# Two-layer hybrid backbone on 8 cores: where layer 1's shift/scale is computed, and LayerNorm and transposes in one loop

## The chip, the cores and the metric

The kernel runs on 8 cores of one Trainium2 chip. Each core takes two context sequences of 256 tokens and one latent sequence of 1024 tokens, 1536 tokens in all; the cores don't talk to each other, and all read the same weights. The metric is the device time of the slowest core in microseconds.

## What is computed

The model width is 1024. Each of two layers takes `cond` (one vector for context, one for latent tokens) and the tokens `x`:

```python
def adaln(cond, w, b):
    m = (jax.nn.silu(cond) @ w + b)[:, None, :]
    return jnp.split(m, 3, axis=-1)

def even_layer(x, cond, h0f, h0b, p):              # layer 0
    shift, scale, gate = adaln(cond, p["ada_w"], p["ada_b"])
    h = x * (1 + scale) + shift
    proj = h @ p["w_in"]
    ya, hf, hb = ssd_mixer(proj[..., :A_IN], h0f, h0b, p)
    yb = conformer_conv_mixer(proj[..., A_IN:], p)
    y = jnp.concatenate([ya, yb], axis=-1) @ p["w_out"]
    x = layer_norm(ALPHA * x + gate * y, p["ln_g"], p["ln_b"])
    return x, hf, hb

def odd_layer(x, cond, p):                         # layer 1
    shift, scale, gate = adaln(cond, p["ada_w"], p["ada_b"])
    h = x * (1 + scale) + shift
    y = chunk_gmlp_mixer(h @ p["w_in"], p) @ p["w_out"]
    return layer_norm(ALPHA * x + gate * y, p["ln_g"], p["ln_b"])
```

`ada_w` is 1024 x 3072: columns 0 to 2047 give shift and scale, the last 1024 the gate. `ssd_mixer` is a Mamba-2 scan in both directions over chunks of 128 tokens, in four channel groups. `layer_norm` is over the 1024 features of a token. What matters here is the end of layer 0 (scan, output projection, LayerNorm) and the start of layer 1 (its adaLN, and `h`, transposed so that features lie on partitions).

## The kernel before

**Names.** All SBUF is one tensor, `arena`, cut up by hand. `resid` holds the tokens in float32 as 12 chunks (tiles) of 128 tokens x 1024. `hT` is the modulated input of a layer in bfloat16, transposed: 8 blocks of 128 features x 1536 tokens. `modT` and `opsc` hold shift and scale of the present layer, `gate_b` its gate. There are eight PSUM banks: `pbank()` hands out banks 0 to 6 in turn, and bank 7 (`ps7`) is used for adaLN's shift/scale sums and for one product at the start of the scan. There are two weight slots, `wslot[0]` and `wslot[1]`, each for 1024 rows x 512 columns in bfloat16; `load_w` takes them in turn, and its transfers go through the POOL queue and turn float32 into bfloat16.

**Order.** The kernel is written as one sequence of calls `E(engine, function, reads, writes)`. Each call is appended to the instruction stream of its engine, and every engine runs its stream in that order. The helper derives semaphore waits from the names in `reads` and `writes`, between engines and also within one, except on PE: a write waits for the last write and for all reads of the same name since, and a read of a PSUM bank counts as a write. `phase()` is a barrier over all five engines, after which the scratch part of the arena is used anew; `kb.barrier(("pe", "act", "dve"))` is one that leaves POOL and SP out.

**Stages.** First, the tokens, adaLN 0 (shift/scale before the transposes, gate after them), the transposes. Then the convolution branch and the first half of layer 0's output projection. Then the scan, for g = 0 to 3: a barrier; two loads into the two slots, `S1` (x, B and C columns) and `S2` (z columns); the projections and short convolutions, which read `S1`; a second barrier; a backward pass with `z_pair`, which reads `S2`; and a forward pass of 14 calls of `p2_step`, in which ACT, PE and DVE hand each other small products for one chunk after another. After g = 1 and g = 3 an output projection of two groups is added to `resid`. Then, after a `phase()`, come three calls in this order: `adaln(1)`, `deepnorm_ln(0)`, `transposes()`. Another `phase()`, and layer 1's projections follow.

**`adaln(L)`** loads six blocks of 512 columns, one `load_w` each. Blocks 0 to 3 are shift and scale: 32 matmuls per block, with the weights as the stationary side and two columns (context, latent) moving. Blocks 4 and 5 are the gate: 16 matmuls of 512 columns per block, with a stationary tile `bcl` in which silu(cond) is spread over 128 columns. With six loads and two slots, block n + 2 can be loaded when PE has read block n. The additions of the bias, which write `modT`, `opsc` and `gate_b`, are returned in a list (`dfr`), for the caller to emit later.

**`deepnorm_ln(0)`** takes, for all 12 chunks, two statistics passes on ACT (Copy and Square, each with an accumulated sum); then, once for all chunks, the mean, variance and reciprocal root as 128 x 12 tiles on DVE and ACT; then, for all 12 chunks, one normalizing pass on ACT and a multiplication and an addition on DVE. Two `tmp` buffers are used in turn.

**`transposes()`** takes, for each tile and each half of its features, four float32 transposes on PE into one bank, and four copies from that bank to `hT` which apply scale and shift: those with even j on DVE, those with odd j on ACT. All eight copies of a tile write the same name `("hT", t)`.

All instructions are emitted from one helper line, so the profile shows them as L112 (the engines) and L128 (the transfers); they are told apart by shape and time.

Of the kernel before, what the change touches and what calls it, by code (L numbers as in the profile page):

```python
# [10 lines left out]
ALU = mybir.AluOpType  # L11
AF = mybir.ActivationFunctionType
AX = mybir.AxisListType

D = 1024
NT = 12
# [211 lines left out]
def build_nc():  # L228
# [17 lines left out]
    with ExitStack() as es:  # L246
        kb = KB(nc, es)
        arena_t = es.enter_context(nc.sbuf_tensor("arena", [128, NW], F32))
        A = Arena(arena_t, NW)
# [10 lines left out]
        def E(eng, f, r=(), w=()):  # L260
            return kb.emit(eng, f, reads=r, writes=w)
# [26 lines left out]
        def rowb(name, a=0, b=None):  # L288
            o, n = RWL[name]
            if b is None:  # L290
                b = n
            return rows_d[0:1, o + a:o + b].broadcast_to([128, b - a])
# [39 lines left out]
        def adaln(L, do_phase=True, part="ab"):  # L332
            deferred = []
            if do_phase:
                phase()
            if "a" in part:
                bcl = [[A.bf(128) for r in range(2)] for k in range(8)]
                adabg = A.f32(1024)
                ada_bufs[L] = (bcl, adabg)
                kb.dma("sp", "adabg", adabg, rowb("adab%dg" % L), writes=["adabg"])  # L340
                E("act", lambda e: e.activation(sc32, P("condT"), AF.Silu), ["pp"], ["sc32"])
                E("dve", lambda e: e.tensor_copy(scb, sc32), ["sc32"], ["scb"])
                for k in range(8):
                    for r in range(2):
                        E("dve", lambda e, k=k, r=r: e.tensor_scalar(bcl[k][r], cb16["ones"], sc32[:, 2 * k + r:2 * k + r + 1], None, ALU.mult),
                          ["sc32"] + C16, [("bcl", k, r)])
            bcl, adabg = ada_bufs[L]
            scbv = scb.rearrange("p (k r) -> p k r", r=2)
            for blk in (range(6) if part == "ab" else (range(4) if part == "a" else range(4, 6))):
                slot, wn = load_w([(ada_d[L][:, blk * 512:(blk + 1) * 512], 0, 0)])  # L350
                if blk < 4:
                    for j in range(4):
                        jj = blk * 4 + j

                        def f(e, slot=slot, j=j, jj=jj):
                            for k in range(8):
                                ins = e.matmul(ps[7][:, jj * 2:jj * 2 + 2], slot[:, k, j * 128:(j + 1) * 128], scbv[:, k, :],
                                               start=(k == 0), stop=(k == 7))
                            return ins
                        E("pe", f, wn + ["scb"], ["ps7"])  # L360
                else:
                    nh = blk - 4
                    for r in range(2):
                        b = pbank()

                        def f(e, slot=slot, r=r, b=b):
                            for k in range(8):
                                ins = e.matmul(ps[b], bcl[k][r], slot[:, k, :], start=(k == 0), stop=(k == 7))
                            return ins
                        E("pe", f, wn + [("bcl", k, r) for k in range(8)], [("ps", b)])  # L370
                        deferred.append(lambda r=r, b=b, nh=nh: E("dve", lambda e: e.tensor_tensor(gate_b[:, r, nh * 512:(nh + 1) * 512], ps[b], adabg[:, nh * 512:(nh + 1) * 512], ALU.add),
                                                                    [("ps", b), "adabg"], [("gate", r)]))
                if blk == 3:
                    def _mod():
                        E("dve", lambda e: e.tensor_tensor(modT, ps[7][:, 0:32].rearrange("p (j r) -> p j r", r=2),
                                                           P("adab%dT" % L).unsqueeze(2).broadcast_to([128, 16, 2]), ALU.add),
                          ["ps7", "pp"], ["modT"])
                        E("dve", lambda e: e.tensor_scalar(opsc, modT[:, 8:16, :], 1.0, None, ALU.add), ["modT"], ["opsc"])
                    deferred.append(_mod)
            return deferred  # L380
# [32 lines left out]
        def transposes(tiles=range(NT)):  # L413
            for t in tiles:
                r = cond_of(t)
                for half in range(2):
                    b = pbank()

                    def f(e, t=t, half=half, b=b):
                        for j in range(4):  # L420
                            k = half * 4 + j
                            ins = e.transpose(ps[b][:, j * 128:(j + 1) * 128], resid[:, t, k * 128:(k + 1) * 128], P("ident"))
                        return ins
                    E("pe", f, [("res", t), "pp"], [("ps", b)])
                    for j in range(4):
                        k = half * 4 + j
                        if j % 2 == 0:
                            E("dve", lambda e, t=t, k=k, j=j, b=b, r=r: e.tensor_scalar(
                                hT[:, k, t * 128:(t + 1) * 128], ps[b][:, j * 128:(j + 1) * 128],
                                opsc[:, k, r:r + 1], modT[:, k, r:r + 1], ALU.mult, ALU.add),  # L430
                              [("ps", b), "opsc", "modT"], [("hT", t)])
                        else:
                            E("act", lambda e, t=t, k=k, j=j, b=b, r=r: e.activation(
                                hT[:, k, t * 128:(t + 1) * 128], ps[b][:, j * 128:(j + 1) * 128], AF.Identity,
                                bias=modT[:, k, r:r + 1], scale=opsc[:, k, r:r + 1]),
                              [("ps", b), "opsc", "modT"], [("hT", t)])
# [6 lines left out]
        def outproj_partial(lhs_fn, lhs_res_fn, nkt, w_d, row0, first, tmp):  # L443
            for nh in range(2):
                parts = []
                done = 0
                slots = []
                while done < nkt:
                    n = min(8, nkt - done)
                    slot, wn = load_w([(w_d[row0 + done * 128:row0 + (done + n) * 128, nh * 512:(nh + 1) * 512], 0, 0)])  # L450
                    slots.append((slot, wn, done, n))
                    done += n
                for c in range(NT):
                    r = cond_of(c)
                    b = pbank()

                    def f(e, c=c, b=b, slots=slots):
                        i = 0
                        for slot, wn, k0, n in slots:
                            for kk in range(n):  # L460
                                ins = e.matmul(ps[b], lhs_fn(k0 + kk, c), slot[:, kk, :], start=(i == 0), stop=(i == nkt - 1))
                                i += 1
                        return ins
                    rd = []
                    for slot, wn, k0, n in slots:
                        rd += wn
                    E("pe", f, rd + lhs_res_fn(c), [("ps", b)])
                    tv, tn = tmp[c % 2]
                    E("dve", lambda e, b=b, r=r, nh=nh: e.tensor_tensor(tv, ps[b], gate_b[:, r, nh * 512:(nh + 1) * 512], ALU.mult),
                      [("ps", b), ("gate", r)], [tn])  # L470
                    rs = resid[:, c, nh * 512:(nh + 1) * 512]
                    if first:
                        E("dve", lambda e, rs=rs: e.scalar_tensor_tensor(rs, rs, ALPHA, tv, ALU.mult, ALU.add), [tn, ("res", c)], [("res", c)])
                    else:
                        E("dve", lambda e, rs=rs: e.tensor_tensor(rs, rs, tv, ALU.add), [tn, ("res", c)], [("res", c)])

        def deepnorm_ln(L, do_phase=True):
            if do_phase:
# [32 lines left out]
        def _body():  # L511
# [172 lines left out]
            def v464(ap):  # L684
                return ap.rearrange("p (r q) -> p r q", r=4)

            for g in range(4):
                kb.barrier(("pe", "act", "dve"))
                for q_ in range(2):
# [290 lines left out]
                          [("ps", bt)], [("yaT", cC)])  # L980

                n2 = len(order2)
                for step in range(n2 + 2):
                    p2_step(step)
                if g % 2 == 1:
                    outproj_partial(lambda kt, c: yaT[:, kt, c * 128:(c + 1) * 128], lambda c: [("yaT", c)], 4, wout0, (g - 1) * 256, False, optmp)

            phase()
            dfr = adaln(1, do_phase=False)
            deepnorm_ln(0, do_phase=False)  # L990
            for d_ in dfr:
                d_()
            transposes()
            phase()
            V = A.bf(NT * 2048).rearrange("p (c g d) -> p c g d", c=NT, g=16)
            Kt = A.f32(2048).rearrange("p (g i) -> p g i", g=16)
# [191 lines left out]
```

How the kernel before makes its waits and increments, by code:

```python
                def body(e):  # L157
                    for waits, fn, inc in self.streams[ename]:
                        for sk, val in waits:
                            e.wait_ge(self.semh(sk), val)
                        if fn is not None:
                            ins = fn(e)
                            ins.then_inc(self.semh(inc[0]), inc[1])
```

## Time and profile before

| | us |
|---|---|
| median of 2 runs | 2042.6 (2012.28 and 2072.91) |
| the profiled execution | 2009.15 |
| its span, slowest core | 2007.5 |
| the eight cores | 1992.4 to 2007.5 |
| PE busy | 1301.5 (65%) |
| DVE busy | 1107.0 (55%) |
| ACT busy | 639.6 (32%) |
| POOL busy | 103.6 (5%) |

The page of the profile describes one execution, on its slowest core. The span runs from the first to the last instruction of that core. A timeline row gives the start in us, the length in us, the engine, its source line, the operation, the tiles written and read with their shapes, the number of instructions merged in the row, and in brackets the idle time of the engine before the row and what ended it. The scan is the stretch from 560 to 1374 us, with group 2's forward pass from about 1101 to 1199; the last output projection of layer 0 ends at 1416, and layer 1's projections begin at about 1540.

### The profile page before, as it was taken

The numbers are of one execution on the slowest core, as the hardware profiler recorded it, in microseconds if no ns is written. First come the engines' busy times: TensorE is split into PE (matmuls) and PEld (weight loads), VectorE is DVE, ScalarE is ACT, GpSimd is POOL, SyncE is SP. The second block draws the span as 40 slices with busy tenths as digits, with TensorE's granted clock in tenths as the row PEclk, the third lists the DMA queues.
The fourth block names the chain that finished last, engine by engine and source line by source line (L and its number), as shares of the span: only waits on it lengthen the run. The fifth ranks groups of instructions, "written<-read, shape, count | busy, mean of one in ns | idle before, by whom it ended". The sixth has DMA issues, their size and how long they took to land.

```text
span 2007.5 us, 20775 instructions; the slowest of 8 cores (1992.4 to 2007.5 us)
## 1 busy us (share of the span) xinstructions
PE 1301.5 (65%) x6400; PEld 655.8 (33%) x6400; DVE 1107.0 (55%) x1878; ACT 639.6 (32%) x1444; POOL 103.6 (5%) x127
## 2 busy tenths in 40 slices
PE   0487878843579655755775667557143979998660
PEld 0333434411246322432333224323022424443320
DVE  3567787844551378247834782578373345554225
ACT  1310001123303355435323554452643551110025
POOL 2010100000010000000000000000000011110000
PEclk9698998976777787877787779778565999998885
DMA  7651221200030210010123100100813223443203
GB/s 114 164 47 16 26 23 16 42 0 0 0 37 1 29 20 4 11 19 9 13 24 34 15 3 14 19 6 1 130 28 74 42 28 37 48 48 53 42 22 125
DMA packets 124891, 69.48 MB, mean 35 GB/s; under 512 B 89200, under 2 KB 120560, under 8 KB 124656
## 3 DMA queue, kind: packets, MB, share of 16 engines
q0 software_dynamic: 114224, 53.22, 21.3%
q1 hardware_dynamic: 10560, 14.95, 2.4%
q8 instruction: 53, 0.87, 0.2%
q14 instruction: 54, 0.44, 0.1%
HBM read 106.70 MB, written 8.39 MB: 57 GB/s over the span
## 4 chain that ended last, share of the span: by engine, by line
PE 39%; DVE 30%; ACT 13%; issue 10%; DMA 6%; DVEq 1%; ACTq 0%; POOL 0%; SPq 0%; POOLq 0%
PE ps L112 39%; DVE arena L112 30%; ACT arena L112 12%; DMA arena<-win 2%; DMA arena<-wout 1%; DMA arena<-xin 1%; DVEq L160 1%; ACT L112 1%; DMA arena<-h0b 0%; DMA arena<-h0f 0%; DMA hfo<-arena 0%; DMA hbo<-arena 0%; DMA arena<-rows 0%; ACTq L160 0%; POOL arena L128 0%
## 5 line engine op out<-in xcount | busy, mean ns | idle before, releaser
L112 PE MATMUL ps<-arena 128*128 128x512 bf16 (+8 forms) x6400 | 1301.5, 366 | 638.7 <-DVE arena L112 378.0
L112 PEld LDWEIGHTS ps<-arena 128*128 128x128 bf16 (+1 forms) x6400 | 655.8, 119 | 1284.0 <-issue 896.8
L112 DVE TENSOR_TENSOR arena<-arena 128x512 f32<-128x512 f32 (+6 forms) x821 | 467.3, 601 | 173.5 <-ACT arena L112 136.3
L112 ACT ACTIVATE arena<-ps 128x512 f32<-128x512 f32 (+5 forms) x540 | 272.1, 516 | 782.0 <-PE ps L112 691.6
L112 ACT ACTIVATE arena<-arena 128x256 bf16<-128x256 f32 (+5 forms) x387 | 211.6, 548 | 343.9 <-DVE arena L112 285.1
L112 DVE SCALAR_TENSOR_TENSOR arena<-arena 128x1596 f32<-128x1596 bf16 (+4 forms) x202 | 231.5, 1146 | 49.1 <-ACT arena L112 33.5
L112 DVE TENSOR_TENSOR arena<-ps,arena 128x512 f32<-128x512 f32 (+2 forms) x251 | 145.2, 580 | 165.6 <-PE ps L112 97.9
L112 ACT ACTIVATE arena<-ps,arena 128x64 f32<-128x64 f32 (+3 forms) x352 | 138.9, 400 | 123.1 <-DVE arena L112 86.8
L128 POOL DMA_DIRECT2D arena<-win x88 | 77.5, 883 | 1014.8 <-PE ps L112 881.9
L112 DVE COPY arena<-ps 128x512 bf16<-128x512 bf16 (+1 forms) x44 | 18.7, 426 | 175.6 <-PE ps L112 173.1
L112 DVE SCALAR_TENSOR_TENSOR arena<-ps,arena 128x512 f32<-128x512 f32 (+2 forms) x99 | 63.5, 641 | 45.1 <-PE ps L112 36.5
L112 DVE TENSOR_TENSOR arena<-arena,ps 128x512 bf16<-128x512 f32 x96 | 65.5, 683 | 16.7 <-ACT arena L112 12.3
L112 DVE TENSOR_SCALAR arena<-arena 128x128 bf16<-128x128 bf16 (+6 forms) x94 | 35.3, 431 | 69.3 <-ACT arena L112 65.9
L112 DVE TENSOR_REDUCE arena<-ps 128x1 f32<-128x512 f32 x48 | 33.2, 692 | 66.6 <-ACT arena L112 66.6
L112 DVE TENSOR_SCALAR arena<-ps,arena 128x128 bf16<-128x128 f32 x96 | 37.4, 407 | 50.2 <-ACT arena L112 49.0
L112 ACT ACT_TABLE_LOAD x21 | 26.9, 1283 | 111.7 <-DVE arena L112 53.1
L112 DVE SCALAR_TENSOR_TENSOR arena<-arena,ps 128x256 bf16<-128x256 f32 (+1 forms) x32 | 17.8, 557 | 52.8 <-ACT arena L112 51.9
L128 POOL DMA_DIRECT2D arena<-wout x10 | 8.4, 842 | 480.9 <-PE ps L112 480.9
L112 DVE MEMSET arena<- 128x2 f32 (+5 forms) x82 | 21.3, 261 | 13.4 <-PE ps L112 5.9
L128 POOL DMA_DIRECT2D arena<-ada x12 | 10.7, 890 | 208.8 <-DVE arena L112 134.5
L112 ACT ACTIVATION_READ_ACCUMULATOR arena<-arena 128x1 f32 x96 | 17.9, 186 | 0.0
L112 ACT ACTIVATION_READ_ACCUMULATOR arena<-ps 128x1 f32 x48 | 9.3, 194 | 0.0
(9 smaller groups left out, 10.9 us busy)
## 6 DMA issues: line engine op xcount, KB each, us to landing
arena<-win POOLq DMA_DIRECT2D x80, 256.0 KB, 4.6
arena<-ada POOLq DMA_DIRECT2D x12, 1024.0 KB, 15.1
arena<-xin POOLq DMA_DIRECT2D x12, 512.0 KB, 24.4
arena<-wout POOLq DMA_DIRECT2D x6, 1024.0 KB, 9.7
yout<-arena SPq DMA_DIRECT2D x12, 512.0 KB, 2.7
arena<-win POOLq DMA_DIRECT2D x4, 1024.0 KB, 11.7
arena<-rows SPq DMA_DIRECT2D x6, 512.0 KB, 6.6
arena<-wout POOLq DMA_DIRECT2D x4, 512.0 KB, 5.4
```

What stands on the lines that cost most here:

```text
L112: ins = getattr(e, name)(*a, **k)
L128: return e.dma_start(out=out, in_=in_)
L160: e.wait_ge(self.semh(sk), val)
```

## The change

The diff does two things.

First, a new part `"A"` of `adaln(1)` is emitted inside the scan, in group 2, after the backward pass and ahead of the first `p2_step`: the four loads of blocks 0 to 3 and their matmuls into bank 7. It takes the `scb` (silu(cond) in bfloat16) that adaLN 0 left. Its deferred additions (`modT`, `opsc`) are emitted after the `phase()` that ends the scan. Part `"b"`, at the old place, makes `bcl` and takes the two gate blocks.

Second, `deepnorm_ln(0)` and `transposes()` give way to one loop over the 12 chunks. `ln_chunk(c)` does all the LayerNorm of one chunk, with statistics as 128 x 1 columns. After chunk c, from c = 4 on, the transposes and copies of tile c - 4 are emitted; those of tiles 8 to 11 come after the loop. The gate additions are emitted after chunk 3. Layer 1's own LayerNorm at the end of the kernel is left as it was.

```diff
@@ in adaln(L, do_phase=True, part="ab")
-            if "a" in part:
+            if part == "A":
+                ada_bufs[L] = (None, None)
+            if ("a" in part) or (part == "b" and L not in ada_bufs) or (part == "b" and ada_bufs[L][0] is None):
                 bcl = [[A.bf(128) for r in range(2)] for k in range(8)]
                 adabg = A.f32(1024)
                 ada_bufs[L] = (bcl, adabg)
...
-            for blk in (range(6) if part == "ab" else (range(4) if part == "a" else range(4, 6))):
+            for blk in (range(6) if part == "ab" else (range(4) if part in ("a", "A") else range(4, 6))):
                 slot, wn = load_w([(ada_d[L][:, blk * 512:(blk + 1) * 512], 0, 0)])
...
+        def deepnorm_pc(L):
+            lng = A.f32(1024)
+            lnb = A.f32(1024)
+            tmp = [A.f32(1024), A.f32(1024)]
+            st = A.f32(NT * 8).rearrange("p (c k) -> p c k", k=8)
+            kb.dma("sp", "lng", lng, rowb("lng%d" % L), writes=["lng"])
+            kb.dma("sp", "lnb", lnb, rowb("lnb%d" % L), writes=["lnb"])
+            E("dve", lambda e: e.memset(st, 0.0), [], [("lnst", c) for c in range(NT)])
+
+            def ln_chunk(c):
+                q = c % 2
+                sn = ("lnst", c)
+                E("act", lambda e: e.activation(tmp[q], resid[:, c, :], AF.Copy, accum_out=st[:, c, 0:1]), [("res", c), sn], [("lntmp", q), sn])
+                E("act", lambda e: e.activation(tmp[q], resid[:, c, :], AF.Square, accum_out=st[:, c, 1:2]), [("res", c), sn], [("lntmp", q), sn])
+                E("dve", lambda e: e.tensor_scalar(st[:, c, 2:3], st[:, c, 0:1], 1.0 / D, None, ALU.mult), [sn], [sn])
+                E("dve", lambda e: e.tensor_tensor(st[:, c, 3:4], st[:, c, 2:3], st[:, c, 2:3], ALU.mult), [sn], [sn])
+                E("dve", lambda e: e.scalar_tensor_tensor(st[:, c, 4:5], st[:, c, 1:2], 1.0 / D, st[:, c, 3:4], ALU.mult, ALU.subtract), [sn], [sn])
+                E("act", lambda e: e.activation(st[:, c, 4:5], st[:, c, 4:5], AF.Ln, bias=pp_eps_ln), [sn, "eps"], [sn])
+                E("act", lambda e: e.activation(st[:, c, 4:5], st[:, c, 4:5], AF.Exp, scale=-0.5), [sn], [sn])
+                E("dve", lambda e: e.scalar_tensor_tensor(st[:, c, 5:6], st[:, c, 2:3], -1.0, st[:, c, 4:5], ALU.mult, ALU.mult), [sn], [sn])
+                E("act", lambda e: e.activation(tmp[q], resid[:, c, :], AF.Identity, bias=st[:, c, 5:6], scale=st[:, c, 4:5]),
+                  [("res", c), sn], [("lntmp", q)])
+                E("dve", lambda e: e.tensor_tensor(tmp[q], tmp[q], lng, ALU.mult), [("lntmp", q), "lng"], [("lntmp", q)])
+                E("dve", lambda e: e.tensor_tensor(resid[:, c, :], tmp[q], lnb, ALU.add), [("lntmp", q), "lnb"], [("res", c)])
+            return ln_chunk
...
+            ada1_dfr = []
             for g in range(4):
...
+                if g == 2:
+                    ada1_dfr.extend(adaln(1, do_phase=False, part="A"))
                 for step in range(n2 + 2):
                     p2_step(step)
...
             phase()
-            dfr = adaln(1, do_phase=False)
-            deepnorm_ln(0, do_phase=False)
-            for d_ in dfr:
+            for d_ in ada1_dfr:
                 d_()
-            transposes()
+            dfr = adaln(1, do_phase=False, part="b")
+            lnc0 = deepnorm_pc(0)
+            LAG = 4
+            for c in range(NT):
+                lnc0(c)
+                if c == LAG - 1:
+                    for d_ in dfr:
+                        d_()
+                if c >= LAG:
+                    transposes([c - LAG])
+            for t in range(NT - LAG, NT):
+                transposes([t])
             phase()
```

## Rows read from the trace of the kernel before

**Rows 1.** Stretches: start:end, length, busy us (instructions) by engine, granted clock, DMA share.

```profile
core 0: us, PE busy (x) PEld busy (x) DVE busy (x) ACT busy (x) POOL busy (x), PEclk, DMA share, GB/s
...
1416.00:1530.00 114.00, 35.74 (x256) 23.42 (x256) 53.55 (x102) 65.33 (x113) 5.25 (x6) 0.56 0.45 70
```

**Rows 2.** Chain of waits from 1416 to 1530 us, shares by line.

```profile
by line: ACT arena L112 41.9%; DVE arena L112 33.0%; issue 21.4%; ACT L112 2.3%; DVEq L160 1.1%; ACTq L160 0.8%; POOLq L160 0.1%
```

**Rows 3.** Timeline of the LayerNorm: statistics, small arithmetic, first normalizing pass.

```profile
1420.98 1.06 ACT L112 ACTIVATE arena<-arena 128x1024 f32<-128x1024 f32 x1 [3.15 <-DVE arena L112]
...
1423.18 0.19 ACT L112 ACTIVATION_READ_ACCUMULATOR arena<-arena 128x1 f32 x1
...
1448.54 0.19 ACT L112 ACTIVATION_READ_ACCUMULATOR arena<-arena 128x1 f32 x1
...
1449.64 1.28 ACT L112 ACT_TABLE_LOAD   x1 [0.92 <-DVE arena L112]
1450.94 0.61 ACT L112 ACTIVATE arena<-arena 128x12 f32<-128x12 f32 x2
...
1451.93 2.38 ACT L112 ACTIVATE arena<-arena 128x1024 f32<-128x1024 f32 x2 [0.38 <-DVE arena L112]
...
1453.34 1.23 DVE L112 TENSOR_TENSOR arena<-arena 128x1024 f32<-128x1024 f32 x1 [1.51 <-ACT arena L112]
1454.74 28.36 DVE L112 TENSOR_TENSOR arena<-arena 128x1024 f32<-128x1024 f32 x23 [0.17 <-DVE arena L112]
```

**Rows 4.** Timeline of adaLN's additions and the transposes' copies, first and last.

```profile
1483.02 0.18 DVE L112 TENSOR_TENSOR arena<-ps,arena 128x32 f32<-128x32 f32 x1
...
1483.48 2.48 DVE L112 TENSOR_TENSOR arena<-ps,arena 128x512 f32<-128x512 f32 x4
...
1485.88 0.40 DVE L112 TENSOR_SCALAR arena<-ps,arena 128x128 bf16<-128x128 f32 x1
1486.38 0.46 ACT L112 ACTIVATE arena<-ps,arena 128x128 bf16<-128x128 f32 x1 [6.87 <-DVE arena L112]
...
1489.58 0.81 ACT L112 ACTIVATE arena<-ps,arena 128x128 bf16<-128x128 f32 x2 [0.61 <-DVE arena L112]
...
1529.28 0.46 ACT L112 ACTIVATE arena<-ps,arena 128x128 bf16<-128x128 f32 x1 [0.61 <-DVE arena L112]
```

**Rows 5.** Timeline of adaLN 1's loads and matmuls, beside the LayerNorm.

```profile
1416.91 1.75 POOL L128 DMA_DIRECT2D arena<-ada  x2 [134.49 <-DVE arena L112]
...
1432.93 0.99 PE L112 MATMUL ps<-arena 128*128 128x2 bf16 x32 [26.23 <-DMA arena<-ada]
...
1439.35 0.99 PE L112 MATMUL ps<-arena 128*128 128x2 bf16 x32 [5.43 <-DMA arena<-ada]
...
1453.25 0.99 PE L112 MATMUL ps<-arena 128*128 128x2 bf16 x32 [5.74 <-DMA arena<-ada]
...
1458.35 10.79 PE L112 MATMUL ps<-arena 128*128 128x512 bf16 x44 [4.10 <-DMA arena<-ada]
```

**Rows 6.** Timeline of group 2: loads into slot 0 and slot 1, and the first scan matmuls.

```profile
1053.81 0.87 POOL L128 DMA_DIRECT2D arena<-win  x1 [39.02 <-PE ps L112]
...
1100.51 0.88 POOL L128 DMA_DIRECT2D arena<-win  x1 [39.00 <-PE ps L112]
...
1102.44 1.44 PE L112 MATMUL ps<-arena 128*128 128x512 bf16 x2 [2.38 <-DVE arena L112]
```

**Rows 7.** Landing times: page's 256 KB loads, adaLN 1's six, the pair issued at 1881.9.

```profile
arena<-win POOLq DMA_DIRECT2D x80, 256.0 KB, 4.6
...
DMA to landing us min/median/max: 9.3/12.0/21.4
...
DMA to landing us min/median/max: 10.0/12.1/14.2
```

**Rows 8.** Stretch at the start of group 2's forward pass, columns as in rows 1.

```profile
1100.00:1105.00 5.00, 2.62 (x6) 1.19 (x6) 3.11 (x9) 1.50 (x4) 0.88 (x1) 0.50 0.57 54
```

**Rows 9.** Groups of ACT's instructions from 1106 to 1230 us, by shape.

```profile
L112 ACT ACTIVATE arena<-arena 128x1 f32<-128x1 f32 x24 | 6.0, 249 | 2.2
...
L112 ACT ACT_TABLE_LOAD x2 | 2.6, 1283 | 2.6 <-PE ps L112 2.5
```

## The prediction

> **What bounds the kernel now.** I read the page first for shares and time, then the chain of waits between the two layers, then the timelines of the stretches that the diff touches. The stretch from 1416 to 1530 us is all that lies between the last output projection of layer 0 and the barrier before layer 1. It is 114 us long, and DVE is busy for 53.6 and ACT for 65.3 of them, PE for 35.7 [rows 1]. The chain there is made of ACT, DVE and the time between their instructions; neither PE nor the adaLN transfers appear in it [rows 2]. So two stages follow each other, LayerNorm and transposes, and each is a relay between ACT and DVE.
>
> In the LayerNorm the first statistics pass starts at 1420.98, and a chunk's two passes take 2.39 us (first start to the second accumulator read's end, 1423.37). All statistics are there at 1448.73; the small arithmetic, with one table load of 1.28, lasts to 1451.93, where the first normalizing pass starts. Then DVE has two passes of 1.23 per chunk and never rests [rows 3].
>
> The transposes run from 1485.88 to 1529.74: 43.9 us for 12 tiles, 3.66 per tile. In a tile eight copies out of PSUM alternate between DVE and ACT, with 0.1 us between one's end and the other's start, because all eight write one dependency name, `("hT", t)`. PE isn't what they wait for [rows 4].
>
> **Part 1: the four shift/scale blocks of adaLN 1.** Before, these are loaded and multiplied under the LayerNorm: PE takes up the blocks at 1432.93 (16.0 us after the first issue), 1439.35 and 1453.25 and the last of the four at 1453.25, each 32 matmuls in 0.99 us, and the gate blocks are multiplied by 1469.1. DVE uses the results only at 1483.02 [rows 4, 5]. The cover is 14 us deep, so taking four blocks away gains nothing there. What comes off the tail of the LayerNorm is the four gate additions, 2.48 us, and two tiny ones; I count them where they go.
>
> They go into group 2 of layer 0's scan, emitted ahead of all its `p2_step`s, and PE runs its stream in order. Two weight slots exist. Block 0 takes slot 0, free at 1053.81, where the POOL queue issues the next group's load today; it will have landed long before. Block 1 takes slot 1, which the last `z_pair` matmuls read: free at 1100.51, when POOL issues that slot's load today. PE's first scan matmul comes at 1102.44 [rows 6]. Now PE must first do blocks 0 to 3. For two loads of 1 MB issued in a row from an idle queue the landing times are 10.0 and 14.2 us; the shortest of an adaLN block is 9.3 and the median 12.0 [rows 7]. So:
> - block 1: issued 1100.5, landed 1110.5, matmuls to 1111.5;
> - block 2: issued 1101.4 (slot 0 is free after block 0's 0.99 us), landed about 1115.7;
> - block 3: issued only at 1111.6, since slot 1 is free only then; with 9.3 to 12 us it lands at 1121 to 1123.6, and its matmuls end about 1123.
>
> PE then starts the scan at 1123.5 in place of 1102.4: 21 us. Behind those matmuls all of `p2_step` is queued on PE, and ACT and DVE wait for that; DVE has only the masks and products of the first step to do meanwhile, at most 1 us gained. Nothing covers it, as the next group starts after a barrier. Lower bound: block 3 in 9.3 us right behind an immediate block 1, 18. Upper: 16.0 for block 1, as under the LayerNorm, then 12, both matmuls and the issue, 28. I take **+21 us**, by the pair of loads that also started from an idle queue. The granted clock is already 0.50, its lower level of 1.2 GHz, when the scan starts [rows 8], so a PE that sat idle loses nothing more there. The loads of group 3, seven of them, are pushed behind the adaLN loads on POOL but land by about 1140, before 1200 when they are needed: nothing.
>
> The Trainium skill, DMA: Bandwidth & Descriptors (Anatomy of one DMA) has a load from GpSimd cost 2.0 us plus the bytes over 436 GB/s, for 1 MB 4.4 us. No load of this size lands in under 9.3 us in this trace [rows 7], so the trace disagrees; by the page the same chain would cost 9 us here and the sum be 2052.
>
> **Part 2: LayerNorm chunk by chunk with lagging transposes.** `ln_chunk(c)` puts on ACT: two statistics passes, Ln, Exp, normalize; on DVE: three tiny ops, one tiny, multiply, add. After chunk c (from 4 on) come the eight copies of tile c-4. Both queues run in this order, so I follow one period.
>
> Chunks 0 to 3: from statistics end to normalize start is 1451.93 - 1448.73 - 1.28 = 1.92 us, now paid per chunk in place of once (the table load stays single: in group 2's scan, with Square, Ln and Exp in each of 12 steps, there are two loads in 124 us [rows 9]). Normalize start to DVE's start is 1.41, to the add's end 4.04 [rows 3]. The next chunk's statistics (1.3 + 2.39 = 3.7 after the same point) hide under that. Period 4.04 + 1.92 = 5.96.
>
> Chunks 4 to 11: the tile's first copy is DVE's and sits behind the add; ACT's four copies alternate with DVE's, and the next chunk's statistics are behind the last of them on ACT. Nothing overlaps any more: 2.39 + 1.92 + 4.04 + 0.1 + 4.16 (1485.88 to 1490.04, a whole tile to ACT's end [rows 4]) = 12.6 us. Today the two stages cost 30 + 44 us for all tiles beside statistics; per tile 2.28 + 2.47 + 3.66 = 8.4.
>
> From the first statistics pass: first normalize at 5.6, fourth at 23.5, its add ends at 27.5, the four gate additions (their PE work is over by about 1446, 25 on this count, so no wait) to 30.0, fifth normalize 31.9, add 35.9, tile 0 done at 40.2. Seven periods of 12.6: 128.5. Tiles 8 to 11 remain, 3.6 each: 143. Today it is 1529.74 - 1420.98 = 108.8 [rows 3, 4]. So **+34 us**. Bounds: +26, if each of eight periods loses 1 us of its gaps, and +42, if each gains one.
>
> PE's transposes run ahead of the copies, as seven PSUM banks allow. The barrier and the weight wait behind it move along unchanged.
>
> **Sum.** 2009.15 of the profiled execution (span 2007.5) + 21 + 34 = 2064, with 2053 to 2079 by the bounds; I say 2065. The median shown is 2042.6, of two runs at 2012.28 and 2072.91, so it is 33 above the profiled one, and a median of few runs after the change may stand higher for the same reason. About 2% (40 us here) can be told from no change.
>
> **Rivals.**
> 1. *The overlap works as named* (the other side). ACT and DVE fill each other's gaps, and the stretch is as long as its busier engine: ACT is busy for 65.3 of the 114 us [rows 1]; 11 more pairs of Ln and Exp at 0.61 [rows 3] make 72, the start (3) and the last tile's tail (4) make 79, -35. With part 1's +21 that is 1995. It decides if ACT's copies of tile c-4 can run before DVE's add of chunk c is over. Against: the first copy is DVE's, emitted after that add, and copies alternate strictly in today's trace. For it: ACT is idle for 43% of this stretch and DVE for 53% [rows 1]. 5%; 1974 without the stall, 2% more.
> 2. *The stall is short.* A lone load of 1 MB lands like today's of 256 KB, in 4.6 us [rows 7], and block 3's chain is 4.6 + 1 + 4.6 + 1 from 1100.5, to 1111.7: +9, 2052; at best PE's wait falls where PE waits anyway, +0, 2043. It decides if a load's time is mostly fixed and not by its bytes. For it: the DMA engines are idle at this point. Against: two slots chain blocks 1 and 3, the next op of PE is on the path, and the shortest 1 MB landing is 9.3. 12%. The Trainium skill's rule, above, would end in this rival.
> 3. *More than order is lost.* Ln and Exp per chunk bring table loads: at 1.28 twice per chunk +31, 2095; or loads in the stall take 16 us each. Rows 9 speak against it. 6%.
> 4. *The diff doesn't do what it says* is partly my forecast: work is interleaved in the text and serial on the engines.
>
> **Chances.** Forecast 75%, rivals 5 + 2, 12, 6%. Slower by over 2%: 75 + 6 and a third of rival 2, less 4 for a forecast sum that ends under 2049, 0.81. Within 2%: 0.16. Faster: 0.03, as even rival 1 in full gives under 2%. Range 2043 to 2103: the short stall below, the dearer loads and a median as raised as today's above.
>
> **What will show it.** In group 2 PE has a wait of about 10 us and two shorter ones for adaLN loads, 20 in sum, with only 128x2 matmuls between, and no 128x512 matmul before them. Between the layers the stretch grows from 114 to about 148 us; one ACT normalize pass comes every 6 us at first, then every 12.6; DVE and ACT are each busy under half of it. I am wrong if the spacing stays under 10 us, if the copies of a tile are found during another chunk's statistics, or if adaLN loads land in group 2 before PE's last `z_pair`.

## The result, and the profile after

The changed kernel takes 2066.16 us, the median of 11 runs, against 2013.63 for the kernel before in the same sessions. Over comparable runs it takes 1.0266 times as long as the kernel before (95% interval 1.0254 to 1.0279): slower, by 53 us. The cores of a die are at times disturbed, in either kernel alike; the ratios here leave such runs out, while the medians, such as the 2042.6 shown before, do not.

The page of the changed kernel, its span and its parts on busy time and on the chain that ended last:

```profile
span 2065.6 us, 20903 instructions; the slowest of 8 cores (2046.0 to 2065.6 us)
PE 1308.0 (63%) x6400; PEld 658.8 (32%) x6400; DVE 1114.4 (54%) x1921; ACT 646.6 (31%) x1466; POOL 103.6 (5%) x127
...
PE ps L112 38%; DVE arena L112 29%; ACT arena L112 13%; DMA arena<-win 2%; DMA arena<-wout 1%; DMA arena<-ada 1%; DMA arena<-xin 1%; ACT L112 1%; DVEq L160 1%; DMA arena<-h0b 0%; DMA arena<-h0f 0%; DMA hfo<-arena 0%; ACTq L160 0%; DMA hbo<-arena 0%; DMA arena<-rows 0%
```

The busy times rose by about 7 us each on PE, DVE and ACT; the span rose by 58 (it is read on another core than before; by core 0, slowest before, it rose from 2007.5 to 2059.6, 52). Most of what was added is waiting, and adaLN's weights (`arena<-ada`) stand in the chain with 1% of the span.

**Where the first part of it lies.** The timeline of group 2's forward pass, answering to [rows 6]:

```profile
1051.40 0.87 POOL L128 DMA_DIRECT2D arena<-ada  x1 [39.05 <-PE ps L112]
...
1100.25 0.88 POOL L128 DMA_DIRECT2D arena<-ada  x1 [47.98 <-PE ps L112]
...
1101.35 0.87 POOL L128 DMA_DIRECT2D arena<-ada  x1 [0.22 <-issue]
...
1112.54 0.99 PE L112 MATMUL ps<-arena 128*128 128x2 bf16 x32 [12.05 <-DMA arena<-ada]
1114.08 0.87 POOL L128 DMA_DIRECT2D arena<-ada  x1 [11.86 <-PE ps L112]
1118.77 0.99 PE L112 MATMUL ps<-arena 128*128 128x2 bf16 x32 [5.25 <-DMA arena<-ada]
...
1125.15 5.22 PE L112 MATMUL ps<-arena 128*128 128x2 bf16 x39 [5.38 <-DMA arena<-ada]
...
1128.48 1.28 ACT L112 ACT_TABLE_LOAD   x1 [26.45 <-PE ps L112]
```

Block 1 can be issued only when the backward pass has let go of slot 1 (1100.25), block 3 only when block 1 is multiplied (1114.08). PE waits 12.05, 5.25 and 5.38 us, and in the last PE row block 3's matmuls and the scan's first ones are merged. The table load is ACT's first work for the scan; before the change it came at 1104.82, now at 1128.48, 23.7 later. The chain of waits from 1098 to 1130 names nothing else of size:

```profile
by line: DMA arena<-ada 72.1%; PE ps L112 18.7%; issue 4.2%; ACT L112 4.0%; ACT arena L112 1.9%; POOLq L160 0.1%; ACTq L160 0.1%
```

**Where the second part lies.** The stretch between the layers, columns as in [rows 1], and the share of each line in its chain, as in [rows 2]:

```profile
1441.00:1583.00 142.00, 32.14 (x128) 20.14 (x128) 61.12 (x145) 71.53 (x135) 1.75 (x2) 0.54 0.14 26
...
by line: ACT arena L112 42.8%; DVE arena L112 35.1%; issue 18.1%; ACT L112 1.8%; DVEq L160 1.7%; ACTq L160 1.1%
```

From adaLN's first load to the load that follows the barrier it was 113.75 us before and is 142.1 now (1441.87 to 1583.96): 28.3 more. ACT and DVE are each busy for half of it or less. One period of the loop with a lagging tile, in the timeline (statistics of chunk 5, small arithmetic, normalize, multiply and add, copies of tile 1, statistics of chunk 6):

```profile
1484.07 1.05 ACT L112 ACTIVATE arena<-arena 128x1024 f32<-128x1024 f32 x1
...
1486.26 0.19 ACT L112 ACTIVATION_READ_ACCUMULATOR arena<-arena 128x1 f32 x1
...
1488.27 1.24 ACT L112 ACTIVATE arena<-arena 128x1024 f32<-128x1024 f32 x1 [0.36 <-DVE arena L112]
1489.62 2.56 DVE L112 TENSOR_TENSOR arena<-arena 128x1024 f32<-128x1024 f32 x2 [1.44 <-ACT arena L112]
1492.10 0.40 DVE L112 TENSOR_SCALAR arena<-ps,arena 128x128 bf16<-128x128 f32 x1
1492.59 0.46 ACT L112 ACTIVATE arena<-ps,arena 128x128 bf16<-128x128 f32 x1 [3.08 <-DVE arena L112]
...
1495.81 0.46 ACT L112 ACTIVATE arena<-ps,arena 128x128 bf16<-128x128 f32 x1 [0.61 <-DVE arena L112]
1496.16 1.05 ACT L112 ACTIVATE arena<-arena 128x1024 f32<-128x1024 f32 x1
```

Only one of the two engines works at a time. ACT's first copy waited 3.08 us, for DVE's multiply, add and first copy; the next chunk's statistics start when ACT's last copy is out. The period is 12.09 us (1484.07 to 1496.16), and from chunk 4 to chunk 11 ACT's normalizing passes follow each other at it, seven periods.

### The profile page after: what moved, and what is told of

Its sections match the earlier page's. It is cut to its first block, busy times and chain, and to the rows that moved or that the text cites. A ratio compares the mean times of both kernels' runs of the same rounds, so it can differ in the third digit from the quotient of the medians.

```text
span 2065.6 us, 20903 instructions; the slowest of 8 cores (2046.0 to 2065.6 us)
## 1 busy us (share of the span) xinstructions
PE 1308.0 (63%) x6400; PEld 658.8 (32%) x6400; DVE 1114.4 (54%) x1921; ACT 646.6 (31%) x1466; POOL 103.6 (5%) x127
## 4 chain that ended last, share of the span: by engine, by line
PE 38%; DVE 29%; ACT 14%; issue 10%; DMA 7%; DVEq 1%; ACTq 0%; POOL 0%; SPq 0%; POOLq 0%
PE ps L112 38%; DVE arena L112 29%; ACT arena L112 13%; DMA arena<-win 2%; DMA arena<-wout 1%; DMA arena<-ada 1%; DMA arena<-xin 1%; ACT L112 1%; DVEq L160 1%; DMA arena<-h0b 0%; DMA arena<-h0f 0%; DMA hfo<-arena 0%; ACTq L160 0%; DMA hbo<-arena 0%; DMA arena<-rows 0%
## 5 line engine op out<-in xcount | busy, mean ns | idle before, releaser
L112 DVE TENSOR_TENSOR arena<-arena 128x256 f32<-128x256 f32 (+5 forms) x832 | 470.0, 596 | 192.4 <-ACT arena L112 154.1
L112 ACT ACTIVATE arena<-arena 128x1 f32<-128x1 f32 (+5 forms) x409 | 217.1, 533 | 356.0 <-DVE arena L112 298.6
L112 DVE SCALAR_TENSOR_TENSOR arena<-arena 128x1596 f32<-128x1596 bf16 (+5 forms) x224 | 235.0, 1049 | 59.0 <-ACT arena L112 42.2
L128 POOL DMA_DIRECT2D arena<-win x88 | 77.5, 884 | 950.3 <-PE ps L112 804.0
L112 DVE TENSOR_SCALAR arena<-arena 128x128 bf16<-128x128 bf16 (+8 forms) x105 | 36.9, 402 | 63.9 <-ACT arena L112 60.4
L112 DVE MEMSET arena<- 128x2 f32 (+6 forms) x81 | 21.4, 264 | 13.9 <-PE ps L112 5.2
(9 smaller groups left out, 10.9 us busy)
```

The lines of the kernel that those rows point to most:

```text
L112: ins = getattr(e, name)(*a, **k)
L128: return e.dma_start(out=out, in_=in_)
```

## The experiments

All ratios are against the kernel before, run in turn on the same chip; "stretch" is the time between the layers, read as above (113.75 before, 142.1 after).

**Part 1 alone.** The changed scan, with the old calls behind it:

```diff
             phase()
             for d_ in ada1_dfr:
                 d_()
             dfr = adaln(1, do_phase=False, part="b")
-            lnc0 = deepnorm_pc(0)
...
+            deepnorm_ln(0, do_phase=False)
+            for d_ in dfr:
+                d_()
+            transposes()
```

> Only part 1 of the change: blocks 0 to 3 of adaLN 1 in group 2 of the scan, with the LayerNorm and the transposes as before. Theory (PE stands in front of the forward pass until block 3 is loaded and multiplied): 2013.6 + 24 = 2037 to 2038, the whole difference between group 2's last z_pair and its first scan matmul, and nothing gained beside the LayerNorm, which covered adaLN 1 anyway (the stretch from the end of the output projection to layer 1 stays 113 to 114 us). Rival (the wait falls where PE waits anyway, and what the changed kernel lost is all in the loop): 2013 to 2018.

Measured: 2033.92, ratio 1.0116 (1.0100 to 1.0132), so 23 us, within a microsecond of the 23.7 seen in the trace (the 2037 expected was added to 2013.6, and beside this run the kernel before stood at 2012.35). The stretch is 113.1: four blocks fewer between the layers saved less than a microsecond there.

**Part 1, spread over the scan's steps.**

```diff
-                if g == 2:
-                    ada1_dfr.extend(adaln(1, do_phase=False, part="A"))
                 for step in range(n2 + 2):
+                    if g == 2 and step in (1, 3, 5, 7):
+                        ada1_dfr.extend(adaln(1, do_phase=False, part="A", blks=[(step - 1) // 2]))
                     p2_step(step)
```

> As the run with only part 1, but block n is loaded and multiplied ahead of p2_step 2n + 1 of group 2, so that a load has one or two steps of the scan (about 8 us each) to land in. Theory (waiting, not work, is the price): the 24 us go but for the 4 x 1 us of matmuls on PE, of which some lies in PE's gaps: 2014 to 2019. Rival (it is the traffic of the loads or the lower clock beside the scan that costs): as much as before, 2035 to 2038.

Measured: ratio 1.0004 (0.9989 to 1.0020). The 23 us are gone, with the same four loads and the same 128 matmuls in the same group. PE's timeline in that pass, with the 32 small matmuls of a block merged into the rows of 39, 34, 34 and 33:

```profile
1102.72 4.90 PE L112 MATMUL ps<-arena 128*128 128x512 bf16 x39 [2.42 <-DVE arena L112]
...
1120.25 1.49 PE L112 MATMUL ps<-arena 128*128 128x128 f32 x34 [1.73 <-DVE arena L112]
...
1140.60 1.49 PE L112 MATMUL ps<-arena 128*128 128x128 f32 x34 [4.81 <-DMA arena<-h0f]
...
1154.12 1.14 PE L112 MATMUL ps<-arena 128*128 128x256 bf16 x33 [0.81 <-DVE arena L112]
```

No wait of PE is ended by an adaLN load, and the blocks fit into PE's idle time. The four loads, each issued at least 7.7 us after the one before, landed in 9.2 to 10.1 us. From its first 128x512 matmul to the next group's, the pass took 96.5 us (1102.72 to 1199.22) against 97.6 in the kernel before (1102.44 to 1200.02), with granted clocks of 0.80 and 0.73, each on its own slowest core. So neither traffic nor the clock was the price, but the place in PE's stream.

**The loop, with that spread.** The whole change, with only the edit above:

> The whole change, but with the blocks of adaLN 1 spread over group 2's steps as in the run before. So against that run only the loop over chunks is new, and against the changed kernel only the stall is gone. Theory (both costs add): 28 us above the spread run, 24 below the changed kernel, so 2042 to 2046; the spacing of ACT's normalizing passes stays 5.5 and then 12.1 us. Rival (the loop's length hangs on adaLN's gate blocks or on PE, not on the order of ACT and DVE): another spacing, and less than 20 us above the spread run.

Measured: ratio 1.0142 (1.0121 to 1.0164), 28.6 us over the kernel before; stretch 142.1, the same as in the changed kernel, spacing again 12.09. The two costs are separate and add: 23 + 29 = 52 of 53.

**Part 2 alone, all of adaLN 1 at its old place.**

```diff
-            for d_ in ada1_dfr:
-                d_()
-            dfr = adaln(1, do_phase=False, part="b")
+            dfr = adaln(1, do_phase=False)
             lnc0 = deepnorm_pc(0)
```

> Only part 2: the loop over chunks, with all six blocks of adaLN 1 loaded and multiplied at their old place and their additions after chunk 3. Theory: in the kernel before, the last gate matmul ended 53 us after the stretch began, and DVE wanted the results only at 67. In the loop DVE wants them after chunk 3, 31 us in, and PE's transposes stand behind the gate matmuls as well, so DVE waits some 22 us for them: the loop costs 28 + 22, 2062 to 2066, about as much as the whole change. Rival (the loop is slow enough to cover adaLN by itself): 2042.

Measured: ratio 1.0235 (1.0213 to 1.0257), 47 us; stretch 162.6. DVE's and ACT's timeline after chunk 3:

```profile
1452.29 0.19 DVE L112 TENSOR_TENSOR arena<-ps,arena 128x32 f32<-128x32 f32 x1 [7.60 <-PE ps L112]
...
1461.43 0.69 DVE L112 TENSOR_TENSOR arena<-ps,arena 128x512 f32<-128x512 f32 x1 [8.67 <-PE ps L112]
...
1467.99 0.59 ACT L112 ACTIVATE arena<-arena 128x1 f32<-128x1 f32 x2 [23.67 <-DVE arena L112]
```

DVE stands at the shift/scale addition and then at the gate additions until PE has multiplied, and ACT's next Ln waits 23.67 us for the small arithmetic queued behind them. The loop costs 28, and 20 more because DVE comes early to adaLN's additions: in the old order it came to them 14 us after PE's last gate matmul.

**The relay, taken away.** The loop with the spread, and the copies dealt out by halves:

```diff
-                        if j % 2 == 0:
+                        hn = ("hT", t, half) if split else ("hT", t)
+                        if (half == 0 if split else j % 2 == 0):
                             E("dve", lambda e, t=t, k=k, j=j, b=b, r=r: e.tensor_scalar(
...
-                              [("ps", b), "opsc", "modT"], [("hT", t)])
+                              [("ps", b), "opsc", "modT"], [hn])
...
-                    transposes([c - LAG])
+                    transposes([c - LAG], split=True)
```

> The spread version of the change (2041) with the copies dealt out otherwise: the four of a tile's first half, one PSUM bank, all on DVE, the four of the second half all on ACT, each half under a dependency name of its own. Same order of calls, same work. Theory (the loop's length is a relay: ACT's copies wait for DVE's, which stand behind the chunk's add): now ACT's copies need nothing of DVE. From a normalize start: add ends 3.9, DVE's copies 5.4, small arithmetic 1.75, next normalize at 7.2 in place of 12.1. With 7 to 8 periods and four faster last tiles: about 46 us less, 1995. Rival (the 12.1 us are work and the cost of many small instructions): under 10 us less, 2032 or more, spacing above 11.

Measured: 1999.01, ratio 0.9945 (0.9927 to 0.9962); stretch 101.1. One period in the timeline:

```profile
1479.79 1.24 ACT L112 ACTIVATE arena<-arena 128x1024 f32<-128x1024 f32 x1 [0.36 <-DVE arena L112]
1480.93 2.09 ACT L112 ACTIVATE arena<-ps,arena 128x128 bf16<-128x128 f32 x4
1481.13 2.56 DVE L112 TENSOR_TENSOR arena<-arena 128x1024 f32<-128x1024 f32 x2 [1.44 <-ACT arena L112]
1482.93 1.05 ACT L112 ACTIVATE arena<-arena 128x1024 f32<-128x1024 f32 x1
1483.60 1.97 DVE L112 TENSOR_SCALAR arena<-ps,arena 128x128 bf16<-128x128 f32 x4
```

ACT's four copies start when the normalizing pass ends, beside DVE's multiply and add, and the spacing of the normalizing passes is 7.41 (1479.79 to 1487.20 for the next). The instructions are the same as in the run of the loop with that spread but for who does which copy, and the stretch is 41 us shorter: so much of it was relay. Two names had tied the alternating copies to each other, `("hT", t)` and that of the PSUM bank, since a read of a bank counts as a write. By the helper's rules either is enough, and the edit takes both away together. That the 12.09 us were work and the cost of many small instructions is refuted; the small arithmetic is still 1.89 of the 7.41 (from the last statistic's end at 1485.31 to 1487.20).

**The order alone.** Copies alternating as before, the next chunk's statistics ahead of them, adaLN spread:

```diff
+            ln_s(0)
             for c in range(NT):
-                lnc0(c)
+                ln_r(c)
+                if c + 1 < NT:
+                    ln_s(c + 1)
                 if c == LAG - 1:
```

> The spread version of the change (2041) with one move: the two statistics passes of chunk c + 1 are emitted ahead of the copies of tile c - 4 and not behind them. The copies alternate as before. Theory: ACT's 2.4 us then lie beside DVE's multiply and add; period 3.9 + 4.1 + 1.4 = 9.4 to 9.6 in place of 12.1, so 18 to 20 us less in all, 2022. Rival (ACT's queue order doesn't matter, since the copies wait for each other anyway): 2041.

Measured: ratio 1.0047 (1.0025 to 1.0070), stretch 121.5, 20.6 us less than with the statistics behind the copies. Here ACT's normalizing pass and the next chunk's two statistics passes (the row of two and the row behind it) stand before DVE's first copy, and the spacing of the normalizing passes is 9.04:

```profile
1486.34 2.19 ACT L112 ACTIVATE arena<-arena 128x1024 f32<-128x1024 f32 x2 [0.35 <-DVE arena L112]
1487.68 2.56 DVE L112 TENSOR_TENSOR arena<-arena 128x1024 f32<-128x1024 f32 x2 [1.44 <-ACT arena L112]
...
1488.71 1.06 ACT L112 ACTIVATE arena<-arena 128x1024 f32<-128x1024 f32 x1
...
1490.15 0.41 DVE L112 TENSOR_SCALAR arena<-ps,arena 128x128 bf16<-128x128 f32 x1
...
1495.38 2.19 ACT L112 ACTIVATE arena<-arena 128x1024 f32<-128x1024 f32 x2 [0.35 <-DVE arena L112]
```

**The same copies without the loop.** Old LayerNorm, then `transposes()` with the copies by halves; adaLN spread.

> The kernel before with the spread adaLN (2013 to 2017), its LayerNorm and transposes one after the other, and only the copies dealt out by halves as in the run with the loop. Theory: DVE's and ACT's four copies of a tile run beside each other, and a tile costs PE's eight transposes, 2.2 us at the low clock, in place of 3.66: 16 to 18 us less, 1996 to 1999. Rival (the alternation costs nothing, PSUM access or the engines' speed sets the pace): no change. If this and the loop with the same copies come out alike, the loop over chunks brings nothing of its own even with the relay gone.

Measured: ratio 0.9891 (0.9847 to 0.9936), 22 us under the kernel before; stretch 92.0. The loop with the same copies has a stretch of 101.1. So with equal copies the old order of stages still beats the loop, by 9 us. The likely reason is the small arithmetic, about 1.9 us in each period of the loop and once in the old order; no run takes away that alone. The 2.2 us that I had expected for a tile was too high. In the timeline of the transposes the copies run without a break at 1.88 us per tile, and it is PE that waits, for a bank to come free:

```profile
1482.11 22.56 DVE L112 TENSOR_SCALAR arena<-ps,arena 128x128 bf16<-128x128 f32 x48
1486.09 1.06 PE L112 MATMUL ps<-arena 128*128 128x128 f32 x8 [0.81 <-DVE arena L112]
```

PE needed 1.06 us for eight transposes and not 2.2, as I had carried over from the stage of [rows 4], where its granted clock was mostly at the lower level. Here PE first ran 24 transposes without a break, at a granted clock of 0.50 (1.2 GHz) and then 0.70, and from 1485 to 1487 it was 1.00 (2.4 GHz); from 1480 to 1505 the mean is 0.84.

**A version built on this.** Statistics and normalizing split up anew, the small arithmetic batched, the two gate blocks moved into the loop, adaLN spread (arguments cut to `...`):

```diff
+            for c in range(NT):
+                E("act", ... activation(tmp[q], resid[:, c, :], AF.Square, accum_out=s2[:, c:c + 1]) ...)
+                E("dve", ... reduce_sum(s1[:, c:c + 1], resid[:, c, :], axis=AX.X) ...)
...
+            norm(0)                                   # ACT, Identity with rstd and nmr
+            for c in range(NT):
+                if c + 1 < NT:
+                    norm(c + 1)
+                E("dve", ... tensor_tensor(tmp[q], tmp[q], lng, ALU.mult) ...)
+                E("dve", ... tensor_tensor(resid[:, c, :], tmp[q], lnb, ALU.add) ...)
+                if c >= 2:
+                    transposes([c - 2], split=True)
+                if c in (6, 9):
+                    for d_ in dq:
+                        d_()
+                if c in (3, 6):
+                    dq = gate_blk(1, 4 if c == 3 else 5, bcl, adabg)
```

> What the theory would have one build, with all the computation: the spread adaLN; sums by DVE (reduce) and squares by ACT beside each other for all chunks; the small arithmetic once for all chunks; then a loop in which ACT normalizes chunk c + 1 ahead of DVE's multiply and add of chunk c and of the copies of tile c - 2, dealt out by halves; the gate blocks' matmuls after chunks 3 and 6, their additions three chunks later; silu(cond) is taken from layer 0. Theory: statistics 12 x 1.2 + the 16 tiles of bcl 2.9, small arithmetic 3, then DVE bound, 2.5 + 1.5 = 4.0 per chunk, gates 2.5, last two tiles 4: 76 to 80 in place of 113.6, so 1975 to 1980. Rival (PE's transposes and gate matmuls, about 40 us at the low clock, become the bound, or the queues wait for each other anew): 1990 or more.

Measured: 1975.50, ratio 0.9823 (0.9793 to 0.9853), stretch 77.5. One thing has to be read with it: three chunks between a gate block's matmuls and its additions take six more PSUM banks of the seven, and the sixth is the one with the context gate's sum, so this kernel's gate for the context tokens is made from overwritten sums. The work is all there. With the additions two chunks behind the matmuls and not three:

```diff
-                if c in (6, 9):
+                if c in (5, 8):
```

> The last kernel again, with the gate blocks' additions two chunks after their matmuls and not three, so that the PSUM banks of the gate sums are read before the transposes come round to them; it computes all of the reference. Theory: the same work on every engine, so 1975 again (the stretch between the layers was 77 us there, against 113.7 in the kernel before), some 90 below the changed kernel. Rival (the earlier additions make DVE wait for PE's gate matmuls): up to 7 us per gate block, 1980 to 1990.

Measured: 1973.16, ratio 0.9805 (0.9790 to 0.9820): 39 us under the kernel before and, by medians of different sessions, 93 under the changed one. The stretch is 73.6 (1414.02 to 1487.58), in which DVE is now busy for 65.9 us of 73, against 53.6 of 114 [rows 1]. The stretch's row and one chunk of the timeline:

```profile
1414.00:1487.00 73.00, 26.27 (x128) 18.58 (x128) 65.94 (x108) 48.46 (x86) 1.76 (x2) 0.64 0.31 51
...
1445.78 2.54 DVE L112 TENSOR_TENSOR arena<-arena 128x1024 f32<-128x1024 f32 x2
...
1448.24 1.96 DVE L112 TENSOR_SCALAR arena<-ps,arena 128x128 bf16<-128x128 f32 x4
1448.42 1.24 ACT L112 ACTIVATE arena<-arena 128x1024 f32<-128x1024 f32 x1 [1.10 <-DVE arena L112]
...
1449.57 2.09 ACT L112 ACTIVATE arena<-ps,arena 128x128 bf16<-128x128 f32 x4
1450.12 2.55 DVE L112 TENSOR_TENSOR arena<-arena 128x1024 f32<-128x1024 f32 x2
```

DVE goes from one pass to the next without idle time, 4.34 us per chunk, and ACT waits for it. With the gate additions one chunk earlier the stretch is 4 us shorter, in one trace each, and not longer as the rival named; the intervals of the two ratios overlap, and why the stretch shrank stays open.

**Is the move of adaLN worth anything there?** As the last run, with blocks 0 to 3 loaded and multiplied between the layers:

```diff
-            for d_ in ada1_dfr:
-                d_()
+            ada1_dfr = adaln(1, do_phase=False, part="A")
...
                 if c == 2:
+                    for d_ in ada1_dfr:
+                        d_()
```

> As the run beside it, but blocks 0 to 3 of adaLN 1 are loaded and multiplied between the layers, as in the kernel before, and not in the scan. Theory: there the fourth block's matmuls ended 37 us after the stretch began, and the shortened stretch wants shift and scale for tile 0 after 24.5, so now adaLN is what the copies wait for: 12 to 14 us more, 1987 to 1989. So moving the blocks pays only once the LayerNorm no longer covers them. Rival (the statistics and the loop cover it still): within 3 us of the run beside it.

Measured: of its four runs only the shortest can be compared, so there is no interval. It is 1985.70, against 1970.47 as the shortest of the run beside it, and the profiled execution has a stretch of 88.2 against 73.6, 14.6 more. The shift/scale addition shows the wait:

```profile
1453.84 4.51 PE L112 MATMUL ps<-arena 128*128 128x2 bf16 x48 [6.09 <-DMA arena<-ada]
1454.94 0.19 DVE L112 TENSOR_TENSOR arena<-ps,arena 128x32 f32<-128x32 f32 x1 [12.70 <-PE ps L112]
```

The fourth block's matmuls begin 36.7 us after the first load (1417.11), and DVE has waited 12.7 us when they are done. That is near the 12 to 14 expected; the size rests on the shortest runs and one trace.

## Why the prediction was right

**The sum.** Forecast 2065, measured 2066.16; forecast ratio 2064/2009 = 1.027, measured 1.0266. That they are so close is in part luck. The first term was 2.7 us too low and the second 5.7 too high, so that their sum of 55 stood 3 above the 52 of the traces; and 2009.15, to which they were added, was 4.5 below the later median of 2013.63.

**Part 1, +21 forecast, 23.7 in the trace, 23 by the run with part 1 alone.** The chain of slots was as told: no wait of PE for block 0, block 1 bound to the last `z_pair`, block 3 to block 1's matmuls. The sizes: block 1's matmuls began 12.3 us after its issue and not after 10.0, and block 3's 11.1 after an issue at 1114.08, against 9.3 to 12 after 1111.6. The pair of loads with 10.0 and 14.2 [rows 7] was too kind a model for block 1; in the spread run, where the loads don't follow at each other's heels, they did land in 9.2 to 10.1. The "nothing gained beside the LayerNorm" of that part was right (stretch 113.1 against 113.75), and so was its claim that group 3's loads would still be in time: the last of them is issued at 1139.1, and no wait of PE in the next 170 us is ended by one.

Two readings were off without moving the sum. The shortest load of 1 MB in the trace before is not the 9.3 us of [rows 7]: two loads of `wout`, issued at 1817.78 and 1828.95, landed in 8.4 and 8.2, so the lower bound of this part should have been about 2 us lower. And PE took up the third of the four blocks in [rows 5] at 1446.52, not at 1453.25, which is the fourth.

**The Trainium skill's rule** (DMA: Bandwidth & Descriptors, Anatomy of one DMA), 4.4 us for such a load, would have put this stall at 9 us. In the changed kernel's forward pass the three landed in 10.9 at the least, so this trace too disagrees with it for these loads. They read 2 MB of float32 for each 1 MB that they write; counted by those, the rule gives 6.8 us, an estimate that is still below every one of them.

**Part 2, +34 forecast, 28.3 in the trace, 28.6 by the run with the loop.** The mechanism held in each step, and each was priced right or a little too high:

| step | forecast us | measured us |
|---|---|---|
| small arithmetic per chunk, without table load | 1.92 | 1.82 |
| normalize start to the first copy | 4.14 | 3.83 |
| eight copies, to the next statistics | 4.16 | 4.06 |
| statistics | 2.39 | 2.38 |
| period with a lagging tile | 12.6 | 12.09 |
| period without | 5.96 | 5.54 |
| first statistics to the last copy's end | 143 | 137 |

The gaps that [rows 3] show before DVE's second pass (0.17) closed up when the passes followed each other, and one-column operands took 0.15 and 0.16 where the twelve-column ones took 0.17; seven periods made 4 us of the 6, and the first, shorter ones 1. The single table load before the small arithmetic held. One cause was told too narrowly: I named `("hT", t)` alone for the alternation, and the name of the bank orders the four copies out of one bank as well.

**The rivals.** *The overlap works as named* fell: spacing 12.09, and ACT's first copy behind DVE's add each time. The condition I gave for it, that ACT's copies run before that add is over, is what the run with copies by halves set up, and then the stretch fell by 41 us, to 101.1, still well above that rival's 79. *The stall is short* fell to the 12.05, 5.25 and 5.38 us of PE's waits, and *more than order is lost* to the unchanged 21 table loads of the page. The upper part of the range, made for a raised median of few runs, was not needed.

**What the forecast left out** is how the two parts hang together. Part 2 alone costs 47 us and not 28, because it asks for adaLN's results after chunk 3; part 1 takes that wait of 20 us away and pays 23 for it in the scan. I had weighed part 1 only against the old LayerNorm, which covered it.

## What to carry to other kernels

Calls that are written interleaved overlap only if, on every in-order queue, nothing stands ahead of them that they don't need: follow one period through each queue, and look for two engines that write one name in turn. Work moved into another stage must be put where its loads have landed, step by step and not in one block at its head, and it pays only if something waited for it where it was. And a batch of small arithmetic done once, between two passes, can be cheaper than the same done per chunk.

## What the runs showed that I had not expected

- Two copies by the same engine follow each other at about 0.5 us (1.96 for four on DVE, 2.09 on ACT), and in alternation a DVE and an ACT copy together take 1.07. So the alternation wasn't slow for its hand-overs of 0.1 us; it kept one of two engines idle.
- PE's granted clock in the transposes came out differently with the copies' pace: 0.54 over the stretch from 1483 to 1530 of the kernel before, 0.84 from 1480 to 1505 with the old order and the copies by halves, where eight transposes took 1.06 us in place of about 2.2. In the loop with the same copies it was 0.55 over the stretch, and eight took 1.94. What decides it was not tried.
